# Asking for the whole input at once, with keys and half of the values between its blocks

### What does this kernel compute?

```python
for l in range(DEPTH):                       # DEPTH = 4
    q, k, v, g_a, b_g, u, g_c = split_projection(x, w_in[l])   # x: (rows, 2048)
    o_att = window_attention(q, k, v, sinks[l])                # 16 heads, 4 KV heads x 64, window 128
    cy, c_state = causal_conv(u, conv_w[l], prev)              # u = c_gate * h_conv
    mix = concat([o_att * silu(g_a), b_g * cy * silu(g_c)])
    x = layer_norm(DEEPNORM_ALPHA * x + mix @ w_out[l], ln_g[l], ln_b[l])
```

### What was edited?

All 13 blocks of input get places of their own: five in the buffer of before, six in the buffer of the resident output weights and two in scratch. Their transfers are asked for at the start without waiting, on the SyncE and ScalarE queues in turn. The identity has its own semaphore and is the only constant that TensorE waits for at the start; the other constants are asked for later, and the two of GpSimd's queue after the first three chunks of weights. The transposes become items ("X") of layer 0's list. Between them stand the pieces of the keys whose rows are there, and the first half of the values of the block before. After the last block come the rest of the keys, then the second half of the values. Values are written out half by half in every layer. The resident output weights and the convolution state are loaded once the last transpose is done.

```diff
     if l == 0:
+
+        ready = {1: [("K", 0, 0), ("K", 1, 0)], 5: [("K", 0, 1)], 6: [("K", 1, 1)], 9: [("K", 0, 2)], 10: [("K", 1, 2)]}
+        for blk in range(NPB + 1):
+            out += [("X", blk, g) for g in range(4)]
+            out += ready.get(blk, [])
+            out += [("V", blk - 1, 0)] if blk >= 1 else []
         for kc2 in range(2):
-            out += [("K", kc2, p) for p in range(np_k)] + [("KT", kc2, 0), ("KS", kc2, 0)]
+            out += [("K", kc2, 3), ("KT", kc2, 0), ("KS", kc2, 0)]
+        out += [("V", blk, 1) for blk in range(NPB)]
     else:
         last = len(z_blocks(l - 1)) - 1
         out += [("K", 0, 0), ("K", 0, 1), ("LC", last, l - 1), ("K", 0, 2), ("K", 1, 0), ("K", 1, 1),
                 ("ZT", last, l - 1), ("K", 1, 2)]
         for kc2 in range(2):
             out += [("K", kc2, p) for p in range(3, np_k)] + [("KT", kc2, 0), ("KS", kc2, 0)]
-    out += [("V", blk, 0) for blk in range(l, NPB)]
-    out += [("VS", 0, 0), ("SC", 0, 0)]
+        out += [("V", blk, half) for half in range(2) for blk in range(l, NPB)]
+    out += [("VS", 0, 0), ("VS", 0, 1), ("SC", 0, 0)]
...
-        xst = [bufB[:, :, :].rearrange("p c m -> p (c m)")[:, 4096 * i:4096 * (i + 1)].bitcast(F32) for i in range(5)]
+
+        xst = ([bufB[:, :, :].rearrange("p c m -> p (c m)")[:, 4096 * i:4096 * (i + 1)].bitcast(F32) for i in range(5)]
+               + [wres[:, 2 * i:2 * i + 2, :].rearrange("p c m -> p (c m)").bitcast(F32) for i in range(6)]
+               + [scr[:, D * i:D * (i + 1)] for i in range(2)])
...
-            e.wait_ge("const_dma", 16 * 5)
-            for blk in range(NPB + 1):
-                st = xst[blk % 5]
-                nrow = xblock(blk)[1]
-                e.wait_ge("x_dma%d" % (blk % 5), 16 * (blk // 5 + 1))
-                for g in range(4):
-                    n = GR.at["X", blk, g]
-                    ring_bank_free(n)
-                    for j in range(4):
-                        kc = g * 4 + j
-                        ins = h.transpose(out=ps[n % 3][:, j * 128:j * 128 + nrow],
-                                          in_=st[0:nrow, kc * 128:(kc + 1) * 128], identity=idf[0:nrow, 0:nrow])
-                    ins.then_inc(sems["pe_group"], 1)
-
+            e.wait_ge("id_dma", 16)
...
+                    if kind == "X":
+                        nrow = xblock(c)[1]
+                        e.wait_ge("x_dma%d" % c, 16)
+                        for j in range(4):
+                            kc = p * 4 + j
+                            ins = h.transpose(out=ps[bank][:, j * 128:j * 128 + nrow],
+                                              in_=xst[c][0:nrow, kc * 128:(kc + 1) * 128], identity=idf[0:nrow, 0:nrow])
+                        ins.then_inc(sems["pe_group"], 1)
...
                         s, m = xblock(c if kind == "V" else NPB)
-                        for half in range(2):
-                            w = wchunk[weight_here(l, ("V", half))]
-                            for kc in range(16):
-                                ins = h.matmul(ps[bank][0:m, half * 128:(half + 1) * 128],
-                                               lhsT=hcols(l, kc, s, m), rhs=w[:, kc, :],
-                                               start=(kc == 0), stop=(kc == 15))
+                        input_here(l, s)
+                        w = wchunk[weight_here(l, ("V", p))]
+                        for kc in range(16):
+                            ins = h.matmul(ps[bank][0:m, 0:128], lhsT=hcols(l, kc, s, m), rhs=w[:, kc, :],
+                                           start=(kc == 0), stop=(kc == 15))
                         ins.then_inc(sems["pe_group"], 1)
...
-            for (t, d) in ((idf, identd), (sinkbc, sinkd), (sinkrow, sinkrd), (cw, cwd), (dms, dmsd)):
+            h.dma_start(out=idf[:], in_=identd[:, :]).then_inc(sems["id_dma"], 16)
+            for blk in range(1, NPB + 1, 2):
+                h.dma_start(out=xst[blk][:, :], in_=x_from(blk)).then_inc(sems["x_dma%d" % blk], 16)
+            for (t, d) in ((sinkbc, sinkd), (sinkrow, sinkrd), (cw, cwd), (dms, dmsd)):
...
-            h.dma_start(out=dm[:], in_=dmd.rearrange("p (t s) -> p t s", t=5)).then_inc(sems["const_pool"], 16)
-            h.dma_start(out=cmask[:], in_=cmd[:, :]).then_inc(sems["const_pool"], 16)
...
+                if m == 2:
+                    h.dma_start(out=dm[:], in_=dmd.rearrange("p (t s) -> p t s", t=5)).then_inc(sems["const_pool"], 16)
+                    h.dma_start(out=cmask[:], in_=cmd[:, :]).then_inc(sems["const_pool"], 16)
                 if i % 4 == 3 and i // 4 < NRES:
                     kc = i // 4
                     e.wait_ge("pe_z", 4 * first_block(l))
+                    e.wait_ge("pe_group", GR.done(0, "X", NPB, 3))
                     h.dma_start(out=wres[:, kc, :], in_=woutd[l * 16 + kc]).then_inc(sems["wres_dma"], 16)
...
             for blk in range(0, NPB + 1, 2):
                 nrow = xblock(blk)[1]
-                if blk >= 5:
-                    e.wait_ge("pe_group", GR.done("X", blk - 5, 3))
-                    e.wait_ge("x_dma%d" % (blk % 5), 16 * (blk // 5))
-                h.dma_start(out=xst[blk % 5][0:nrow, :], in_=x_from(blk)).then_inc(sems["x_dma%d" % (blk % 5)], 16)
+                h.dma_start(out=xst[blk][0:nrow, :], in_=x_from(blk)).then_inc(sems["x_dma%d" % blk], 16)
```

More of the change, by code:

```diff
@@ L171, in layer_order @@
             out += [("K", kc2, p) for p in range(3, np_k)] + [("KT", kc2, 0), ("KS", kc2, 0)]
-    out += [("V", blk, 0) for blk in range(l, NPB)]
-    out += [("VS", 0, 0), ("SC", 0, 0)]
+        out += [("V", blk, half) for half in range(2) for blk in range(l, NPB)]
+    out += [("VS", 0, 0), ("VS", 0, 1), ("SC", 0, 0)]
     return out + mixed_order(l)
 ORDER = [layer_order(l) for l in range(DEPTH)]
-RING = ("SC", "K", "KT", "KS", "V", "VS", "G", "Q", "CC", "CH", "CB", "CG", "UC")
+RING = ("X", "SC", "K", "KT", "KS", "V", "VS", "G", "Q", "CC", "CH", "CB", "CG", "UC")
 SCALAR_FREES = ("SC", "K", "KT", "VS", "Q", "CC", "UC")
@@ L207, in __init__ @@
                 self.at[l, kind, c, p] = n
-                scalar = kind in SCALAR_FREES or (kind == "V" and c == NPB - 1)
+                scalar = kind in SCALAR_FREES or (kind == "V" and c == NPB - 1) or (kind == "X" and p % 2 == 0)
                 if scalar:
@@ L235, in weight_table @@
         for item in ORDER[l]:
-            if item[0] not in RING or item[0] in ("SC", "UC"):
+            if item[0] not in RING or item[0] in ("X", "SC", "UC"):
                 continue
@@ L239, in weight_table @@
             name = {"KT": "K", "KS": "K", "VS": "V"}.get(kind, kind)
-            keys = [("V", 0), ("V", 1)] if name == "V" else [(name, c)]
-            for key in keys:
-                seen.setdefault(key, []).append(GR.at[l, kind, c, p])
+            seen.setdefault((name, p if name == "V" else c), []).append(GR.at[l, kind, c, p])
         for key, groups in seen.items():
@@ L272 @@
 SEMAPHORES = (
-    ["const_dma", "const_pool", "const_dve", "pe_group", "ring_act", "ring_dve", "tanh_done",
+    ["id_dma", "const_dma", "const_pool", "const_dve", "pe_group", "ring_act", "ring_dve", "tanh_done",
      "state_dma", "v_new", "qs_done", "conv_dve", "conv_act", "conv_smp", "conv_mixed", "ucol_done",
@@ L280 @@
      "xb_cast", "pe_ht", "ht_copy", "kv_out", "uc_out", "cache_out"]
-    + ["w_dma%d" % i for i in range(3)] + ["x_dma%d" % i for i in range(5)]
+    + ["w_dma%d" % i for i in range(3)] + ["x_dma%d" % i for i in range(NPB + 1)]
     + ["zr_out%d" % i for i in range(2)] + ["x_in%d" % i for i in range(3)] + ["x_out%d" % i for i in range(3)])
@@ L456, in input_here @@
                 if l == 0:
-                    e.wait_ge("ring_act", 2 * (blk + 1))
-                    e.wait_ge("ring_dve", 2 * (blk + 1))
+                    for g in range(4):
+                        e.wait_ge(*GR.free[GR.at[0, "X", blk, g]])
                 else:
                     e.wait_ge("ht_copy", 2 * (first_block(l - 1) + z_blocks(l - 1).index(blk) + 1))
-            e.wait_ge("const_dma", 16 * 5)
-            for blk in range(NPB + 1):
-                st = xst[blk % 5]
-                nrow = xblock(blk)[1]
-                e.wait_ge("x_dma%d" % (blk % 5), 16 * (blk // 5 + 1))
-                for g in range(4):
-                    n = GR.at["X", blk, g]
-                    ring_bank_free(n)
-                    for j in range(4):
-                        kc = g * 4 + j
-                        ins = h.transpose(out=ps[n % 3][:, j * 128:j * 128 + nrow],
-                                          in_=st[0:nrow, kc * 128:(kc + 1) * 128], identity=idf[0:nrow, 0:nrow])
-                    ins.then_inc(sems["pe_group"], 1)
+            e.wait_ge("id_dma", 16)
             for l in range(DEPTH):
@@ L513, in _ @@
                         e.wait_ge("pt_sbuf", gs + 1)
-                        e.wait_ge(*GR.free[GR.at[l, "V", NPB - 2, 0]])
-                        e.wait_ge("v_new", 2 * l + 1)
```

(55 more changed lines are left out.)

### What does the profiler show before the change?

The page is one execution under the profiler, slowest core; times in us unless marked ns, Lnnn a source line. Parts: engine busy times, 40 slices in busy tenths (PEclk is TensorE's granted clock), DMA queues, the critical chain, the costliest instruction groups (busy, mean ns, idle before and its releaser), DMA issues.

```text
span 3018.6 us, 53805 instructions; the slowest of 8 cores (3003.7 to 3018.6 us)
## 1 busy us (share of the span) xinstructions
PE 2814.2 (93%) x18176; PEld 1548.8 (51%) x18176; DVE 1746.7 (58%) x4240; ACT 980.5 (32%) x2742; POOL 151.5 (5%) x286
## 2 busy tenths in 40 slices
PE   2899999998999999999889999999989999999898
PEld 2755555554446555555544655555544555454443
DVE  1146666665773466666667446666667445556667
ACT  1123333333431333333333233333333233333320
POOL 0000000000000000000000000000000000000000
PEclk8899999999999999999999999999999999999999
DMA  6243332334334433333253344444343444444342
GB/s 169 68 73 50 63 57 50 63 51 92 133 128 93 75 64 58 62 62 60 42 168 135 89 80 71 71 66 69 64 140 128 102 80 77 71 71 78 79 146 101
DMA packets 60379, 256.21 MB, mean 85 GB/s; under 512 B 6992, under 2 KB 12560, under 8 KB 47616
## 3 DMA queue, kind: packets, MB, share of 16 engines
q0 software_dynamic: 43680, 145.18, 28.9%
q1 hardware_dynamic: 14976, 101.10, 9.2%
q10 hardware_dynamic: 1456, 6.49, 0.7%
HBM read 356.19 MB, written 45.78 MB: 133 GB/s over the span
## 4 chain that ended last, share of the span: by engine, by line
PE 75%; DVE 14%; issue 5%; ACT 3%; DMA 3%; DVEq 1%; ACTq 0%; POOLq 0%
PE ps L449 45%; PE ps L558 18%; PE ps L505 3%; PE ps L674 3%; ACT sb_Sp L729 2%; DVE sb_Sp L896 2%; PE ps L493 2%; DVE sb_negm L901 2%; PE ps L520 2%; DVE sb_scr L1048 1%; DMA sb_bufB<-xin 1%; DVE sb_scr L1052 1%; ACT sb_scr L800 1%; DVE sb_Sp L907 1%; PE ps L472 1%
## 5 line engine op out<-in xcount | busy, mean ns | idle before, releaser
L449 PE MATMUL ps<-sb_bufA,sb_wbuf 128*128 128x512 bf16 (+5 forms) x4864 | 916.5, 346 | 16.4 <-DVE sb_bufB L1030 16.4
L449 PE MATMUL ps<-sb_bufB,sb_wbuf 128*128 128x512 bf16 (+5 forms) x4864 | 842.1, 328 | 23.6 <-DVE sb_bufA L1030 23.6
L449 PEld LDWEIGHTS ps<-sb_bufA,sb_wbuf 128*128 128x128 bf16 x4864 | 433.8, 98 | 449.2 <-issue 26.6
L449 PEld LDWEIGHTS ps<-sb_bufB,sb_wbuf 128*128 128x128 bf16 x4864 | 408.2, 98 | 420.9 <-issue 36.3
L729 ACT ACTIVATE sb_Sp<-sb_Sp,sb_negm 128x257 f32<-128x257 f32 x608 | 304.6, 503 | 866.6 <-DVE sb_negm L901 866.6
L904 DVE RECIPROCAL sb_rden<-sb_den 128x2 f32<-128x2 f32 x304 | 50.5, 166 | 393.5 <-ACT sb_Sp L729 393.5
L896 DVE SCALAR_TENSOR_TENSOR sb_Sp<-sb_dm,ps 128x256 f32<-128x256 bf16 x608 | 229.2, 419 | 55.0 <-PE ps L493 46.1
L558 PE MATMUL ps<-sb_wres,sb_bufB 128*128 128x512 bf16 (+1 forms) x1056 | 247.5, 385 | 9.3 <-DVE sb_bufB L1087 4.8
L737 ACT CAST sb_PTsb<-ps 128x512 bf16<-128x512 f32 x304 | 175.7, 578 | 213.3 <-PE ps L505 211.6
L1104 POOL DMA_DIRECT2D sb_wbuf<-win x208 | 110.3, 531 | 2550.7 <-PE ps L449 1731.2
L558 PE MATMUL ps<-sb_wres,sb_bufA 128*128 128x512 bf16 (+1 forms) x960 | 228.8, 390 | 7.9 <-ACT sb_bufB L858 4.4
(11 more groups left out here) (157 smaller groups left out, 2359.3 us busy)
## 6 DMA issues: line engine op xcount, KB each, us to landing
sb_wbuf<-win POOLq DMA_DIRECT2D x208, 512.0 KB, 5.3
sb_wres<-wout POOLq DMA_DIRECT2D x48, 512.0 KB, 7.6
xres<-sb_bufA SPq DMA_DIRECT2D x20, 1024.0 KB, 3.9
sb_bufB<-xres SPq DMA_DIRECT2D x18, 1024.0 KB, 4.9
sb_bufA<-xin SPq DMA_DIRECT2D x11, 1024.0 KB, 5.0
xres<-sb_bufB SPq DMA_DIRECT2D x10, 1024.0 KB, 3.9
sb_bufA<-xres SPq DMA_DIRECT2D x9, 1024.0 KB, 4.8
y<-sb_bufB SPq DMA_DIRECT2D x8, 1024.0 KB, 3.9
```

Of the source, the lines that this page charges most:

```text
L449: ins = h.matmul(ps[bank][:, 0:n], lhsT=w[:, kc, :], rhs=hcols(l, kc, s, n), start=(kc == 0), stop=(kc == 15))
```

### What were the times without the change?

| what | before |
|---|---|
| time, median of three runs | 3,021.92 us |
| the profiled execution's own time | 3,020.14 us |
| its span on the slowest core (cores 3,003.7 to 3,018.6) | 3,018.6 us |
| TensorE busy over the span | 2,814.2 us, 93% |
| share of TensorE in the chain that ended last | 75% |
| granted TensorE clock, 0 to 50, 50 to 110 us, and 110 to 130 us | 0.87, 0.74, 1.00 |
| TensorE's waits for input blocks in the first 300 us | 41.3 us in 6 waits, longest 8.6 us |
| its transposes of the input, busy (12 blocks, samples) | 36.1 us, 2.0 us |
| its wait for the last of the ScalarE queue's five constants, at the start | 23.0 us |

### What happened to the run time?

Faster: a run takes 1.6% less time than it did.

The ratio to the kernel before is 0.9843, with a 95% interval of 0.9827 to 0.9860: about 2,974 us (2,972.06 and 2,975.36 us in two executions) against about 3,021 us (3,019.23 to 3,021.92 us in four), 47 us sooner.

A forecast was written before the change was run, and what follows sets the result against it. TensorE, 93% busy, was taken as the bound: layer 0's keys and values would end at 108 us instead of 153.2, 45 us sooner, and the shift would reach the end nearly whole, giving 2,977 us, range 2,964 to 2,998.

The forecast's parts named there:

- lets the keys and half of the values fill the waits for input: Layer 0's start: the 88 us of TensorE work keeps its size, but keys and half the values fill waits up to 8.6 us.
- Layer 0, forecast to be through at 108 us instead of 153.2, 45 us sooner: End of layer 0's keys and values: 10 us of work done by 27 us, the other 78 us follow with few waits.
- The third chunk of weights was expected to hold TensorE to 27 us: Layer 0's start: block 1 and this chunk, 22 us to landing, hold TensorE to about 27 us, some 10 us of work done.
- their old 38 us: Layer 0's transposes: 38 us of the stretch's 88 us of TensorE work, a size the change leaves as it was.
- The transfers, put at 233 GB/s and through by 65 us: Layer 0's loads: 12.6 MB of input and 1.5 MB of weights need about 60 us, all there by roughly 65 us.
- The next weights: Layer 0 after 27 us: counted with banks and arrivals among a few us of waits before 108 us.
- After them nothing in the change touches the order of the work.: After layer 0's keys and values: the order of work stays the same, so no gain or loss is forecast there.
- TensorE as the bound: Whole program: TensorE, 93% busy, bounds it, so how late it gets through layer 0's keys and values matters.
- the shift that reaches the end: From layer 0's keys and values to the kernel's end: a shift there, forecast 45 us, should arrive nearly whole.
- The rival named for no gain: Layer 0: third weight chunk lands only at 75 us, the rest ends near 153 us, time stays 3,021 us; no separate chance.

### Why was the prediction right, and where its reasons were wrong?

**The time.** 2,977 us was forecast, with 2,964 to 2,998 as the range; about 2,974 was measured. The size is right by two errors that cancel: too much was expected of layer 0, nothing of layers 1 to 3.

**The main cause.** Most of the gain came from asking for six of the thirteen blocks of input in time, and the rest from layers 1 to 3 (below). In the kernel before, ScalarE's queue asked for the odd blocks, and its loads stood in program order behind its copies of the block before; so they were asked for at 25.9 to 92.2 us, and TensorE waited 41.3 us in six waits. Moving these six loads to the SyncE queue, with all else as before, cut the waits to 7.8 us and the time by 38 to 39 us, to 2,982.6 to 2,983.8 us. The prediction had these waits in its rows and did not ask why the blocks came late. It took them for gaps to be filled with other work.

**The change "lets the keys and half of the values fill the waits for input".** This is the step that failed: the filling brought nothing. With the order undone and the transfers as changed, the kernel took 2,974.04 and 2,975.34 us, the same. Its transposes end at 63 us with 16.0 us of waits for input left, and 48 us of keys and values after them end at 112. The interleaved order does fill these waits, down to 3.2 us, but it makes TensorE wait 16.0 us for weights that the old order does not need before 63 us, and so it ends at the same point. With the new order but the odd blocks asked for late again, the kernel took 3,001.96 to 3,006.45 us, and its waits for input were 43.5 us, no fewer than before: only 1.05 us of other work stood between asking for such a block and needing it.

**Layer 0, forecast to be through at 108 us instead of 153.2, 45 us sooner.** The forecast's 153.2 is that of one core. At the first instruction after the values, the latest core came to 114.9 instead of 152.6, and the mean of the cores to 111.6 instead of 149.0, 37.4 sooner. Two terms were off. The third chunk of weights was expected to hold TensorE to 27 us; it held it to 39.1, with waits of 4.6 and 8.4 us for two chunks, since it took 36.2 us to land among the input. The other way, the transposes were taken over with their old 38 us, 5.4 for two blocks; with the waits gone a block took 2.06 us, and all of them 30.2. The transfers, put at 233 GB/s and through by 65 us, ran at 261 GB/s over the first 50 us and were through by about 57. The next weights cost 3.0 us of waiting on the slowest core.

**"After them nothing in the change touches the order of the work."** It does, in every layer. With the values written half by half, the second chunk of their weights is needed only when the first half of all blocks is done. Before, it was needed after 1.07 us of values, and TensorE waited for it once in each of layers 1 to 3, 5 to 10 us together by core; after the change these waits are gone. With the halves side by side again in these layers the kernel took 2,982.2 us in two executions and 2,987.9 in a third, and the mean span rose by 6.8 us. The forecast had nothing for this; by luck it makes up for what layer 0 fell short of.

**TensorE as the bound, and the shift that reaches the end.** Both right: what was gained by the first instruction after layer 3's values, 47.2 us in the mean of the cores (2,367.2 instead of 2,414.5), is still 45.8 us in the mean span. And with only two parts of the change kept, all asking on the SyncE queue and the values half by half, the kernel took 2,972.45 us, as little as with the whole change.

**The rival named for no gain,** the third chunk landing at 75 us, had the right direction: the weights did come later among the thirteen blocks, and TensorE was held by them to 39.1 us instead of the 27 forecast, by 12 us rather than 48.

### What carries over to other kernels?

When an engine waits for a transfer, look first at when the transfer was asked for and what stands ahead of it in the asking engine's program; a load behind that engine's own copies runs no earlier than they do, however many places are free. One idle queue with the old buffers did here what thirteen places and a new order were written for. And before work is moved into a wait, check two things. It must stand between the ask and the landing: with late asks the interleaving stood outside, but for 1.05 us, and left 43.5 us of waits. And what it needs must have landed itself: with asks in time it filled the waits for input and waited 16.0 us for its weights.

### What did the runs show of the hardware?

**One queue was enough for the input.** With all blocks on the SyncE queue the DMA engines were full between 40 and 50 us, at a share of 1.02 and 329 GB/s; with two queues the change had 0.95 and 261 over its first 50 us. These are stretches of the kernel before with all blocks on the SyncE queue:

```profile
30.00:40.00 10.00, 9.53 (x74) 8.12 (x75) 6.23 (x9) 4.97 (x9) 0.00 (x0) 1.00 0.99 260
40.00:50.00 10.00, 6.64 (x55) 5.54 (x53) 4.15 (x6) 3.82 (x7) 0.00 (x0) 1.00 1.02 329
50.00:60.00 10.00, 5.99 (x48) 4.89 (x47) 4.15 (x6) 3.27 (x7) 0.00 (x0) 1.00 0.69 225
```

The Trainium skill states in "DMA: Bandwidth & Descriptors", section "Issuing engines are not separate DMA queues", that transfers started by several engines run on the same 16 DMA engines, and that only the time of issuing is saved. The trace agrees: the first instruction after layer 0's values stands at 110.5 us in the mean of the cores with one queue for the input, and at 111.6 with two.

**Transposes by themselves had the full clock.** In the same three stretches TensorE does nothing but transposes, with waits under 2 us between them, and the granted clock is 1.00, the level of 2.4 GHz. In the kernel before, with waits of 5 to 9 us between the bursts, it was 0.66 to 0.77 between 60 and 90 us:

```profile
60.00:70.00 10.00, 5.31 (x32) 4.85 (x32) 2.77 (x4) 2.34 (x4) 0.00 (x0) 0.77 0.34 116
70.00:80.00 10.00, 4.65 (x28) 4.48 (x29) 1.73 (x3) 1.76 (x3) 0.00 (x0) 0.66 0.37 122
80.00:90.00 10.00, 4.83 (x27) 4.62 (x26) 2.12 (x4) 1.76 (x3) 0.00 (x0) 0.76 0.41 122
```

With all transposes first and the input asked for at once, where waits of about 3 us stand between the bursts, it was 0.67 to 0.84 between 20 and 50 us. A block took 2.08 us at the full clock, and 2.7 in the kernel before (5.41 for two).

**A wait of 3 us cost up to another 3, but not on every core.** After the change, on core 3, the second half of the values began after a wait of 3.00 us and its 224 matmuls took 15.56 us; the clock was 0.50, the level of 1.2 GHz, for the first 3.1 us, and 0.60 in the mean of the next 3.5. On core 5 it went the same way. On core 4 the wait was as long, the clock stayed at 1.00, and the same matmuls took 12.76 us:

```profile
98.52 15.52 PE L667 MATMUL ps<-sb_wbuf,sb_bufA 128*128 128x128 bf16 x224 [2.97 <-DMA sb_wbuf<-win]
96.94 12.76 PE L667 MATMUL ps<-sb_wbuf,sb_bufA 128*128 128x128 bf16 x224 [2.93 <-DMA sb_wbuf<-win]
```

On core 6 it was 12.76 us after 2.94, on cores 2 and 1 14.07 and 14.39 us after 2.87 and 3.63, and on cores 0 and 7 12.76 after 1.19 and 1.14. So the length of the wait alone does not tell what it costs. In layers 1 to 3 such a loss was at most a small part of the matter: with the waits for weights back there, 5 to 10 us by core and 7.0 in the mean, the mean span rose by 6.8 us.
